# One sigmoid for two score units, three x buffers in the first pass, orders redrawn

### What does this kernel compute?

```python
h = rmsnorm(x, norm_g)
q, k, v, z_a, u_b, v_b, z_b, g_a, g_b = split(h @ w_in)        # w_in: 1024 x 5632
# stick-breaking attention, per head
z = q @ k.T / 8
before = s_idx < t_idx
log_keep  = where(before, log_sigmoid(-z), 0)
log_stick = cumsum(log_keep, reverse=True) - log_keep
w = where(before, exp(log_sigmoid(z) + log_stick), 0)
y_a = (w @ v) * silu(z_a)
y_b = spatial_gating(gelu(u_b), gelu(v_b), ...) * silu(z_b)
merged = sigmoid(g_a) * (y_a @ w_up_a) + sigmoid(g_b) * (y_b @ w_up_b)
out = rmsnorm(x + merged @ w_out, final_norm_g)
```

### What does the change do?

One ScalarE sigmoid of 2048 columns reads both PSUM halves (four banks) and writes two ring slots. TensorE's next unit in either half waits for that whole sigmoid, and so does VectorE's product of either unit. In the first pass x has three buffers where it had two, and ScalarE's squares go to a buffer of their own where they went to that of the normalized block. In the second pass x has four buffers where it had three and one for the last block. The scratch for GpSimd's DMA descriptors is 2048 bytes where it was 8192. The order strings of TensorE, ScalarE, VectorE and SyncE are drawn anew.

```diff
-nc = bass.Bass("TRN2", target_bir_lowering=False, dynamic_dma_scratch_size=8192)
+nc = bass.Bass("TRN2", target_bir_lowering=False, dynamic_dma_scratch_size=2048)
...
-    ZP = [nc.alloc_psum_tensor("lp%d" % j, [128, 1024], F32)[:] for j in range(2)]
+    ZPP = nc.alloc_psum_tensor("lp", [128, 2048], F32)[:]
+    ZP = [ZPP[:, 1024 * j:1024 * (j + 1)] for j in range(2)]
...
# pe_slot: what frees a half of the score buffer
             if kind == "z":
-                e.wait_ge(a_sig, x + 1)
+                e.wait_ge(a_sig, x // 2 + 1)
...
# act_sig, now for even k only
-        e.wait_ge(t_z, k + 1)
-        e.activation(out=ring[:, slot(k), :], in_=ZP[TICK["z", k] % 2], func=AF.Sigmoid,
+        e.wait_ge(t_z, k + 2)
+        e.activation(out=ring[:, slot(k):slot(k) + 2, :], in_=ZPP.rearrange("p (s n) -> p s n", s=2), func=AF.Sigmoid,
                      scale=-0.125).then_inc(a_sig, 1)
...
# dve_pr
-        e.wait_ge(a_sig, k + 1)
+        e.wait_ge(a_sig, k // 2 + 1)
...
# the x buffers and squares of the first pass
-    xb1 = [uview(32 * KB + 4 * KB * i, 4 * KB, F32) for i in range(2)]
+    xb1 = [uview(o * KB, 4 * KB, F32) for o in (32, 36, 76)]
+    sqx = uview(80 * KB, 2 * KB, BF16)
...
-        if blk >= 6:
-            e.wait_ge(v_hb, blk - 1)
+        if blk >= 7:
+            e.wait_ge(v_hb, blk - 2)
         e.dma_start(out=x1buf(blk), in_=x_d[blk * 128:(blk + 1) * 128, :]).then_inc(x1_landed(blk)[0], 16)
...
# act_rest, rms
-                if a >= 4:
-                    filled(e, "T", a - 2, 0)
-                e.activation(out=hb1[a % 2] if a >= 4 else sq1[a], in_=x1buf(a), func=AF.Square,
+                if a >= 5:
+                    e.wait_ge(a_ss, a)
+                e.activation(out=sqx if a >= 4 else sq1[a], in_=x1buf(a), func=AF.Square,
                              accum_out=c_ss(a)).then_inc(a_ss, 1)
...
# the x buffers of the second pass
-    xr = [uview((40, 52, 66)[i] * KB, 4 * KB, F32) for i in range(3)]
+    xr = [uview(o * KB, 4 * KB, F32) for o in (40, 52, 66, 76)]
-    xend = uview(32 * KB, 4 * KB, F32)
...
 PE_ORDER = unpacked(
...
-    "2a2f2a2f2afafafafao2a2f2aoafaf2a5fafaf2of2a4f2a2o2a2f2a2f2a3f2a4f2a2f2a2f2aof2a2f2a2f2a2f2a7f2a3fa3f"
...
+    "2a3fafaf2a3f2a2f2aof2aof2a3f2afo2a3f2a2fo3f2ao3f2a2f2a3f2a2o2a2f2a3f2a4f2a3f2a2fo2ao2f2a3f2a3f2a3f2a"
...
```

More of the change, by code:

```diff
@@ L33 @@
 PE_ORDER = unpacked(
-    "17f2a4f2a3f2a3faf2a3f2a5f2a6f2a28f2a4f2a6f2afa3f2a5fa2fa2fafao2a3f2afafaf2a2f2a2f2aof2a2faoa4fof2a5f"
-    "2a2f2a2f2afafafafao2a2f2aoafaf2a5fafaf2of2a4f2a2o2a2f2a2f2a3f2a4f2a2f2a2f2aof2a2f2a2f2a2f2a7f2a3fa3f"
-    "a4f2ao3f2a2o2a3fao2a2f2a4fa3f2ao2f2a2f2a2f2afo2a3f2a16fofa2fa4fa2fa3f2a2o2a4f2a2f2a2f2a2f2aof2a4f2a1"
-    "1f3o2a2f2a4f2a3f2a3o2a2f2afo2a2f2a2f2a7fafa2f2a4f2a2f2a3f2a3f2a3f2a5fo2a2f2ao5f2a2oa11fa3f2a3f2afo2a"
-    "2faf2afaf2af2afo2f2a2o2aof2afoa3f2a2f2a2f2a3f2a2f2aof2a2f2ao2fa5fa4fa4f2a3f2a2f2a3f2a3o2a2f2a3f2a6f2"
@@ L39 @@
[L39 to L47, removed]
-ACT_ORDER = unpacked(
[L49 to L57, removed]
@@ L58 @@
-DVE_ORDER = unpacked(
[L59 to L72, removed]
@@ L73 @@
-SP_ORDER = unpacked(
[L74 to L78, removed]
+    "16f2a4f3afa5fa2fa3f2a6f2a12fa10fa10f2a6f2a6f2a2f2a3f2a3fa2fafa2f2afa2f2a3f2aof2afo2a2f2a2f2af2a2fo3f"
@@ new lines @@
+    "2a2fafaf2a3f2a2f2aof2aof2a3f2afo2a3f2a2fo3f2ao3f2a2f2a3f2a2o2a2f2a3f2a4f2a3f2a2fo2ao2f2a3f2a3f2a3f2a"
+    "5fa2fa2fafafo2a3f2afo2ao2f2a3f2a4f2a3f2a2of2a3f2a2f2a3f2a3f2ao6fa8fa7f2a2f2a3fo2ao2f2a3f2a3f2a3f2ao2"
+    "f2a4f2a7f2a2o2ao2f2a3f2a4f2a3f2ao2f2a4f2a2fo2a6f2a2o2a5f2a3f2a3f2a3f2a3f2a5f2a2o2f2a6f2ao2a14f2aof2a"
+    "2f2a2f2a2f2aof2a2f2a2ofof2afafao2afo2a3f2a3f2a3f2a3f2a5f2a3f2a3f2a2fo2f2ao2a3f2a3f2a3f2a3f2a3of2a3f2"
+    "a4f2a3f2a3f2ao5fa2fa11f2a2fo2a7f2a3f2aof2afo2aof2af2afof2a2fo2a4f2af2a2fo2a3f2a3f2afo2a3f2a2f2afo2a3"
@@ new lines @@
+    "f2afo2ao6fafa4f2a3f2a2o2a3f2a3f2a3f2a3f2a3f2afo2a2f2aof2a3f2a11fofafa2f2a9f2a2o2a2f2af2aof2ao3f2afo2"
+    "a5f2a5f2a3f2a4f2ao5fa2fa4f2a3f2a2fo2a4f2af2o2a3f2aof2a3f2a3f2ao2f2a3f2a3f2ao5fafa6f2a10fo2a3f2a3f2af"
+    "o2afo2a2f2ao2a3f2a2o2a2f2a2f2a7f2a2f2a4f2a2fo2a3f2ao2f2a2fo2a3f2a3f2a3fo2a3f2af2o2a3f2a3f2a3f2a6f2a3"
+    "f2ao3f2ao2f2a3f2ao6fo2a4f2a3f2a6fafa2o2a2f4a2f2afo3f4a4fafa2f2ao3f2ao2f2a3f2af2o2a5f2ao3f2a3f2a2fo2a"
+    "3f2a3f2a3f2ao2f2a2f2a6fa2fa4f2a2o2f2a3f2ao2f2a3f2a9f2ao8f2a3f2afo4ao2a2f2aof2a4f2a4fafa2f2ao3f2a2fo2"
@@ new lines @@
+    "a3f2a3o2a3f2afo2a3f2a3f2a3f2a3f2aof2a3f2a3f2a4f2a2f2ao3f2a2fo2afo2a3f2a3f2afo2aof2a3f2a3f2a10fafa3of"
+    "2a3f2a3f2a2f2af2a3f3afaofo2a3f2a3f2a2fo2a2fo2a3f2a2fo2a3f2a3f2a2fo2a3f2a2of2a3f2a3f2a3f2a6f2afafao3f"
+    "2ao3f2a3f2a2of2a4f2a4f2a6f2a10f2ao6f2a2fof2ao3f2a3fof2a2f2a6f2a2fofo5f3o4f3o36f")
+ACT_ORDER = unpacked(
+    "6rea2e2aer2ea3eaereaerer2er3ea2ear2ea2er2ar8ae2a2earaeaeaeara2e3aeae6aeaear2ar2are3aeae3ae3a2eara2ea"
+    "eaeaeraear2arae2a2e2ae5aea2eare2a2eaeaearar3areaeaeaea3ereae2ae3aeaear2aeraeaereae4aea2eaeaeraeae6ae"
+    "aea2eaea2ea2eaea2eae3ae2aegerege2ge2ge2gaeraerareaea2e2a2e8aeaeaeaea2e2a2e6a2eaeae4ararar2areae2ageg"
+    "egrgreg2egaereae2geareaeae2aeae7a2e2a2e2aeae2aeae3a2e2aeae4arar2ar2ara2eagere3gereaeaearar2eae4ga2ea"
+    "2e2ae3a2e2a2eaeae3a2e2a2e2a2e5arar2ar2aeaeaerag2egergr3g2e2geaera2er2aeaeaeae5a2e4a2e2a2e2aeae2a2e2a"
+    "2e4ar5a2raeraea2ea2ge2geraerera2erae4ga2eaeaeae7a2e2a2e2aeaea2e2aeaeaeae5ar2ar2aerarea2eae3gegerge3g"
+    "erearerae2aeae2a2e6a2e2a2e4a2e2a2e2aeaeaeae6ar2arar4aera3eageg2e5gregaerea2reae2a2e5a2e4a2e3a2e2a2e3"
+    "a2e2a2eaeae5ar2arar2ar2ea2ger2e2grege2garer3ea2eagea2e2aeae4a10e4r")
@@ new lines @@
+DVE_ORDER = unpacked(
+    "4re5rer2er4e3r2er2er4e2r2e2r2pr2e2rep2e2re2pr2p2epr3ererer2pe4rp2rpr2erpere2prpxepx5pyepxrepxe2rey2e"
+    "pyx2epxrexrperyr2pr3pepe2r2prexpyrexyperpxp2e3prpr3e2pxpexrepye3r3p2er2e2peprpr6pyxeprxerpxperexeyre"
+    "2p2erxpepr2p2rp2e2rpxpepere2prpr2ey2epererxepxe2pep2rxpererpre2pexrexprpypr3pere2xe2pey2epeprepr2per"
+    "prexrpex2pe2pxpexpx3pep2exypep2er2p2rpx4p3x3rp2rpxpe2r2perpry2rp4rp3rp4rerprpep2rp2r2peype2rxpx2e2r2"
+    "pepex2pr2er4p2ex3p2er4preperx2pepye2xpereperer2pxexe2pe2p2e3repreprperprprpx3rx2r2px2rpryp2e3prprx8r"
+    "p3re2rp2rpep2rprex2erpre2r2p2exy3p2exrepe2prpxpxe2px2pe4prpe3pepryperepr2xepexererpe2pepxeprepepe2pe"
+    "rpre3pr2pxrp5rp3r2p2rp2ryprxpre2rerx3rprxrx2re3re4rxp2epere3rpe4pepepr3p2exrpe4pyr3eper2pxrpxp2epxpe"
+    "xre2pr2erepe2pxpepepre2rperx2peprpyerpxrpxrp2rpx4rerp2rperpx5rp2rxrpe2r2p2re2rp4rxeperereryr2pe2per5"
+    "pepe3prxpepex2pepex2p2rpe2pxp2erxpepx3prp2er2erpepepreprepeypepxerxe2pr2xr2prprp2rprp2rprp2xrperprpr"
+    "eprp2rp2rp7rpxrepe5rpr2er2pr2e2r2pyp2epxpxerpe3p2x2pe2pe2rpxpepepx2e2p2rpx2pe3pere2peprpy2erp3epe2pr"
+    "2x3erxex3r3pr2p2r2p2rp2rpxpre2rpe2r2prx5rxp2rp3rerprprp2rep2rpr2er2e3r2pepyer2xe2pe2xpexrx3pe4perpe3"
+    "pexper2pepe2pr6peprep2ep2rypexex2pxp2erpeprexerpexpxp2rx2p2r5pr2prxpr2p3rpepreyrp4rp3r2p4rp3re2r2prp"
+    "re3r2x2e2r2e2rxepepxpx2e4prxprepe2pxe3px2pr2e2prpe6prepepy2preper2er2xepepxprexeperpreprxpr2ep2rxrx2"
+    "p3rx5rp2r2p2re3re3rp2rpr2prperp2re3rpepepyp2eprprpr2pr8xy2er2er2er2er2er2er2er2er2er2erere2r2e3r")
@@ L79 @@
+SP_ORDER = unpacked(
+    "26fq3fdfq5fqdfd2fqfdfdy2fyzfdq3f2dq2fyfzdzyfd5fdqdfy3fdz2fqzy2f3dfqd8fq4fd2fzqfdfdqd4f2yfzdydz3fyfzf"
+    "d5fqd3fdfdfyd3fz2fd3fzdfydqz5f2dq4f3dy2dy2fd4f2dfdfd2fdfzd2fd2f2dz2fdfyqfzy4fd2fqy4d2fdfq3d3fy2fzfdq"
+    "f2df2q2dzf3d9fdfyd3f2dfz2d2fyd2fdfd2yd3fdfdz3fq2dz2d3f3d2fzdfd2fq2fz3dfydfd4fd3f4dq4fdfdzd2fyfdfdqdy"
+    "fdfdfzd4fdfdy3f3dfqz2dfdydfd2fqfzdfyf2dqdfd2f4d7fdzdf2d5fd2fdfdfdy2dy2f2dfdfz4fy5f6d5f")
 BY_VECTOR = ()
@@ L139, in build_nc @@
     zab = [sb("za%d" % i, 512, BF16) for i in range(4)]
-    UBYTES = 76 * KB
+    UBYTES = 82 * KB
     U = sb("U", UBYTES // 4, F32)
@@ L218, in build_nc @@
     t_f, a_f, v_f = sem("t_f"), sem("a_f"), sem("v_f")
-    d_x0, d_x1 = sems("d_x0", 4), sems("d_x1", 2)
+    d_x0, d_x1 = sems("d_x0", 4), sems("d_x1", 3)
     a_ss, v_ts, g_rs, v_hb, a_zs = sem("a_ss"), sem("v_ts"), sem("g_rs"), sem("v_hb"), sem("a_zs")
@@ L228, in build_nc @@
     d_w = sems("d_w", 3)
-    d_hT, d_ya, d_xr, d_out = sem("d_hT"), sem("d_ya"), sems("d_xr", 3), sems("d_out", 3)
+    d_hT, d_ya, d_xr, d_out = sem("d_hT"), sem("d_ya"), sems("d_xr", 4), sems("d_out", 4)
     d_wv, a_g, v_z, v_za, a_ge, a_sz, v_gs, a_lsq, v_ln, g_vr = (
@@ L233, in build_nc @@
     a_za, a_sx = sem("a_za"), sem("a_sx")
-    d_xe, d_oe = sem("d_xe"), sem("d_oe")
+    d_oe = sem("d_oe")
     v_yb, v_m, v_os, a_os, g_or, v_fin = sem("v_yb"), sem("v_m"), sem("v_os"), sem("a_os"), sem("g_or"), sem("v_fin")
@@ L356, in build_nc @@
     TICK = {x: r for r, x in enumerate(ENT)}
+    assert all(TICK["z", k] % 2 == k % 2 for k in range(NU))
     NTK = len(ENT)
@@ L432, in sp_setup @@
         yield 1
-        for blk in range(4, 6):
+        for blk in range(4, 7):
+            if blk == 6:
+                e.wait_ge(d_w1[3], 16)
             sp_x1(e, blk)
@@ L452, in x1buf @@
     def x1buf(blk):
-        return x0[blk] if blk < 4 else xb1[blk % 2]
```

(41 more changed lines are left out.)

### Where does the old version spend its time?

One profiled execution on the slowest core, in us unless ns is written; L12 is line 12 of the kernel. 1 busy time (PEld: TensorE's weight loads), 2 busy tenths in 40 slices (PEclk: granted clock), 3 DMA queues, 4 the chain that ended last, 5 costly groups with the idle time before them and its releaser, 6 DMA issues.

```text
span 1349.4 us, 26140 instructions; the slowest of 8 cores (1336.1 to 1349.4 us)
## 1 busy us (share of the span) xinstructions
PE 1286.2 (95%) x7399; PEld 549.6 (41%) x7399; DVE 1123.3 (83%) x1539; ACT 1066.4 (79%) x1324; POOL 149.8 (11%) x152
## 2 busy tenths in 40 slices
PE   4999989998999999999999999999999999999997
PEld 2444434443443344344444444444443444343433
DVE  4468866867869888988899899899899999999976
ACT  2759988886889888988977988888788889877851
POOL 2110101111101002100200110030011002001201
PEclk9999999999999999999999999999999999999999
DMA  9888978788554357344545543653555345445563
GB/s 224 188 176 166 155 133 153 180 151 180 119 171 182 121 172 239 130 134 171 201 160 187 196 157 110 227 196 130 174 181 183 118 173 192 154 136 196 203 211 121
DMA packets 85194, 227.74 MB, mean 169 GB/s; under 512 B 9152, under 2 KB 50112, under 8 KB 77888
## 3 DMA queue, kind: packets, MB, share of 16 engines
q1 hardware_dynamic: 75696, 194.09, 45.4%
q0 software_dynamic: 9360, 31.99, 12.9%
HBM read 201.01 MB, written 52.30 MB: 188 GB/s over the span
## 4 chain that ended last, share of the span: by engine, by line
PE 74%; DMA 7%; issue 6%; DVE 6%; ACT 5%; POOL 1%; DVEq 0%; ACTq 0%; SPq 0%; POOLq 0%
PE ps L748 14%; PE lp L814 10%; PE ps L849 8%; PE ps L771 8%; PE ps L701 8%; PE ps L781 7%; PE ps L741 5%; DMA U<-x 4%; PE ps L704 4%; PE ps L735 3%; ACT ring L1030 3%; PE lp L830 2%; PE lp L820 2%; DMA U<-w 1%; DVE ring L1376 1%
## 5 line engine op out<-in xcount | busy, mean ns | idle before, releaser
L1030 ACT ACTIVATE ring<-lp 128x1024 f16<-128x1024 f32 x576 | 562.6, 1029 | 103.4 <-PE lp L814 72.2
L1376 DVE TENSOR_TENSOR ring<-ring 128x1024 f16<-128x1024 f16 x516 | 352.2, 686 | 30.3 <-DVE ring L1376 23.9
L1384 DVE TENSOR_TENSOR ring<-ring,X 128x4096 f16<-128x4096 f16 x144 | 327.1, 2284 | 13.4 <-ACT X L1046 13.3
L748 PE MATMUL ps<-U 128*128 128x512 bf16 x1024 | 244.6, 380 | 1.0 <-DVE U L1122 0.9
L814 PE MATMUL lp<-q,kT 64*128 64x512 bf16 x1152 | 212.0, 408 | 17.1 <-ACT ring L1030 12.2
L701 PE MATMUL ps<-U 128*128 128x512 bf16 x768 | 182.6, 386 | 9.9 <-DVE U L1112 5.0
L849 PE MATMUL ps<-ring,dvr 128*64 128x512 f16 x1152 | 145.9, 386 | 4.0 <-DVE za L1399 2.8
L748 PEld LDWEIGHTS ps<-U 128*128 128x128 bf16 x1024 | 92.4, 98 | 127.9 <-issue 29.2
L814 PEld LDWEIGHTS lp<-q,kT 64*128 64x128 bf16 x1152 | 74.1, 138 | 157.5 <-issue 153.1
L771 PE MATMUL ps<-U 128*128 128x512 bf16 x512 | 122.2, 380 | 0.4 <-DVE U L1293 0.2
L781 PE MATMUL ps<-U 128*128 128x512 bf16 x512 | 119.1, 380 | 0.3 <-DVE U L1346 0.3
(11 more groups left out here) (89 smaller groups left out, 1320.8 us busy)
## 6 DMA issues: line engine op xcount, KB each, us to landing
U<-w_s SPq DMA_DIRECT2D x64, 768.0 KB, 4.9
U<-w_s SPq DMA_DIRECT2D x42, 1024.0 KB, 6.3
U<-x SPq DMA_DIRECT2D x60, 512.0 KB, 7.0
dvr<-dv_s SPq DMA_DIRECT2D x144, 128.0 KB, 5.3
out<-U POOLq DMA_DIRECT2D x31, 512.0 KB, 4.0
hT_s<-U SPq DMA_DIRECT2D x8, 1024.0 KB, 11.2
U<-hT_s SPq DMA_DIRECT2D x8, 1024.0 KB, 8.1
w_s<-wr POOLq DMA_DIRECT2D x16, 384.0 KB, 13.5
```

Of the source, the lines that this page charges most:

```text
L748: ins = e.matmul(ps, lhsT=w[:, o + c * 128:o + (c + 1) * 128], rhs=hT3[:, c, :], start=(c == 0), stop=(c == 7))
L1030: e.activation(out=ring[:, slot(k), :], in_=ZP[TICK["z", k] % 2], func=AF.Sigmoid, scale=-0.125).then_inc(a_sig, 1)
L1376: e.tensor_tensor(out=ring[:, slot(k), :], in0=ring[:, slot(k - 1), :], in1=ring[:, slot(k), :], op=ALU.mult).then_inc(v_pr, 1)
L1384: e.tensor_tensor(out=ring[:, k:k + 4, :], in0=ring[:, k:k + 4, :], in1=Xb[s % NX].unsqueeze(1).to_broadcast([128, 4, 1024]), op=ALU.mult) ...
```

### What were the times without the change?

| | before |
|---|---|
| median of 3 executions | 1352.81 us (1352.29 to 1354.86) |
| profiled execution | 1351.01 us |
| its span, slowest core | 1349.4 us (cores 1336.1 to 1349.4) |
| PE busy | 1286.2 us (95%) |
| DVE busy | 1123.3 us (83%) |
| ACT busy | 1066.4 us (79%) |
| POOL busy | 149.8 us (11%) |
| granted TensorE clock, mean of a core | 0.993 to 0.998 |

### What was predicted before the run?

The prediction took TensorE to bound the kernel where the change acts, busy 296.69 of 300 us from 600 to 900 us. Sum: 1353 - 5 (TensorE's waits for ScalarE) - 5 (x buffers) = 1343 us, range 1328 to 1359.

### Faster or slower?

Change in run time: +2.7%.

The kernel after took 1390.4 us (median of the undisturbed executions, 1390.05 to 1390.72), against 1352.8 before: ratio 1.027, 95% interval 1.0252 to 1.0287. It is 2.7% slower.

The account below looks back on a forecast made before the run.

Parts of the forecast that it names:

- I count no loss: Score buffer halves filled, read and freed together: three half-fills, 2.7 us, cover the read between pairs, so the cost is zero.
- strongest other side: Pairs in lockstep: 0.1 us TensorE wait at each of 288 gives 1372 us, half that 1357; slower had chance 0.28.
- ScalarE relieved by 50 us: ScalarE's sigmoids: one of 1883 ns replaces 2 x 1029 over 288 pairs, taking busy time from 1066 to 1016 us.
- 175 ns per instruction: ScalarE's PSUM reads: fixed cost of each instruction, beside 0.834 ns a column, from reads of 1029 and 602 ns.
- 5 us back on TensorE's waits for ScalarE: TensorE's score matmuls: of 12.2 + 3.2 us waited for ScalarE, the joined sigmoid wins 5 us.
- 5 us for the x buffers: First stage, x loads on the chain of waits: a third buffer, one more block in flight, wins about 5 us.

### Why was the prediction wrong?

The forecast was 1343 us, 1328 to 1359, with 0.58 for faster. The time was 1390.4.

**The main cause** has two parts, each measured with nothing else changed. The larger is the redrawn orders. With the new x buffers, and with each half of the score buffer filled, read and freed by itself, the kernel takes 1338.4 us in the old orders and 1372.6 us in the new ones, 34.2 us more. The smaller is that both halves are now freed together by one sigmoid. Giving each half its own sigmoid and release again, and nothing else, brought TensorE's waits for sigmoids from 44.3 us back to 12.1 (12.2 before) and the kernel from 1390.4 to 1372.6 us. Two sigmoids in place of the one, that wait and release together, took 1395.8 us, so it is the common release and not the long read. From before to after the steps are 1352.3 - 13.9 (x buffers) + 34.2 (orders) + 17.8 (common release) = 1390.4 us.

Of the 34.2 us, 4 are a late start of the first projection matmul (26.4 us instead of 21.6): with the start of VectorE's order put back the kernel took 1386.3 us. In the rest TensorE waits not for sigmoids, 12.1 us against 11.1, but for VectorE, 50 us against 22 (5.2 of them at the late start), and for ScalarE's logarithms, 6.9 against 2.0. Which places in the new orders make VectorE late is not shown. Bringing the units, sigmoids and products of a pair together in the old orders cost 35 us too (1338.4 to 1373.6), but that is no proof of one cause: there TensorE waits 26.7 us for sigmoids, and the products were moved together, which the new orders don't do.

**"I count no loss" for the shared halves** is the step that failed. The forecast reasoned that the 2.7 us of three half-fills (a half-fill is four projection matmuls) between two pairs cover one read of 1.9 us and one short ScalarE operation, and that the new order has mostly three. Counted in the new TensorE order, 179 of the 287 gaps between pairs have three half-fills or more, and 108 have fewer, 13 of them none. The waits lie there: 37 of TensorE's 44.3 us fall ahead of the pairs behind those 108 gaps, 7 us on the other 179. Where pairs are dense a pair takes 2.78 us with 0.90 us of ScalarE idle in each, against 1.91 us in the old orders where the halves are freed one by one. The long gaps do not pay that back: before the change TensorE had 3 idle us in the 300 from 600 us on. In the old orders with pairs brought together 165 of the 287 gaps have fewer than three half-fills, and there the common release costs 61 us (1373.6 to 1434.8). The forecast had named this mechanism as its strongest other side, 0.1 us at each of 288 pairs. It measured (44.3 - 12.2) / 288 = 0.11 us. The mechanism and its size were in hand, and were set at zero in the sum.

**The redrawn orders have no term in the sum**, and they cost the most, 34.2 us. This is also why the other side that the forecast named, 1372 us, was too low. In the old orders with only the pairs brought together the common release cost 61 us, where in the new ones it costs 17.8; so the new orders serve the pair, but no order that was tried came to where the pair paid.

**ScalarE relieved by 50 us** was mis-sized. The whole change took 24 us off it (1066.4 to 1042.5), and joining alone 13.5 us in the new orders (1056.0 to 1042.5) and 12.5 in the old ones (1064.9 to 1052.4). The rest came with the new orders, most of it because ScalarE loads an activation table 77 times in them instead of 83, 1.28 us each. 175 ns per instruction came from means of single durations, 1029 and 602 ns. But the group was busy 562.6 us for 576 instructions, 977 ns each, which is less than the mean of one: neighbours overlap. Two sigmoids of 1024 back to back take 1.94 us and one of 2048 takes 1.88, and a pair written as two instructions with the same waits had a period of 2.84 instead of 2.78 us. The Trainium skill, Perfetto Trace Analysis, section "Optimizing Scalar/DVE Operations", puts ScalarE's overhead on PSUM at about 51 ns of engine time, with the profiled latency about twice that; the 60 ns here agree with the first. The same section of the Trainium skill says that where ScalarE isn't saturated but makes bubbles on other engines, breaking up instructions may let work complete sooner. ScalarE was 79% busy, and the two directions of this study agree: joining cost 18 and 61 us at equal orders.

**5 us back on TensorE's waits for ScalarE** had the wrong sign: the waits grew by 32 us. With the waits left alike, one instruction in place of two took the kernel from 1395.8 to 1390.4 us; that is about the 5 us, and it lies under the loss of the common release.

**5 us for the x buffers** had the right sign and was too small: alone, with the own buffer for squares and the smaller descriptor scratch, they took the kernel to 1338.4 us, 13.9 less. The forecast went by the loads on the chain of waits and TensorE's idle time in the first stage. The wait it should have followed was ScalarE's 17.5 us for x between 100 and 340 us, that delayed the bank reads TensorE waits for; it is gone with the third buffer, and TensorE's two longest waits there, 4.7 and 3.4 us, with it. How much each of these buffers brings, and the scratch, was not separated. The gain is in the kernel after as well, hidden under the loss.

### What carries over to other kernels?

Before joining two instructions that read a double buffer, ask what the joined one holds: if it holds the whole buffer, the double buffer has become a single one, and where uses are dense the price is the full round trip (here 0.90 us of ScalarE idle per pair), not the instruction's length. Count the short gaps in the order, not the usual one: here 108 of 287 carried 37 of 44 us. Read what joining saves from two back-to-back instructions in the timeline, or from a group's busy time over its count, and not from mean durations. When a change bundles a structural part with new orders, forecast each alone, the orders too; here the x buffers were worth 14 us and lay under 52 us of loss, 34 of it from orders that had no term.

### What did the runs show of the hardware?

A ScalarE instruction that reads 2048 columns over four PSUM banks runs at the pace of shorter ones, 1877 ns, and two of 1024 back to back are 1.94 us from the first's start to the second's end though each is listed with 1.03. Dependent VectorE products placed back to back leave 0.17 us between them (with the x buffers alone 134 such waits, 23.2 us in all; with the products brought together in pairs 235, 41.4 us). This is the timeline of the kernel before:

```profile
699.44 0.69 DVE L1376 TENSOR_TENSOR ring<-ring 128x1024 f16<-128x1024 f16 x1 [0.17 <-DVE ring L1376]
...
700.12 1.94 ACT L1030 ACTIVATE ring<-lp 128x1024 f16<-128x1024 f32 x2
700.31 0.69 DVE L1376 TENSOR_TENSOR ring<-ring 128x1024 f16<-128x1024 f16 x1 [0.17 <-DVE ring L1376]
```
